# Down projection of six of eight FFN groups from seven half-size products, and one staging of the next x in place of two

### What is the reference?

```python
D_MODEL, D_FF = 2048, 5632
h = rmsnorm(x, norm_mix_g)
x = x + concat([multiscale_pool(...), spatial_gating(...)]) @ w_out   # of h @ w_in
h = rmsnorm(x, norm_xattn_g)
x = x + memory_cross_attention(h, rmsnorm(mem, norm_mem_g), w_q, w_k, w_v, w_o)
h = rmsnorm(x, norm_ffn_g)
x = x + (silu(h @ w_gate) * (h @ w_up)) @ w_down
return rmsnorm(x, final_norm_g)
```

### What was edited?

The hidden chunks are grouped anew for each pass: 12, 12, 8, 12 in the first, 12, 12, 12, 8 in the second. Groups 0 to 2 of either pass take their down projection from seven half-size products: per panel, the 2x2 blocks are two tiles of tokens by odd and even hidden chunks, and even and odd hidden chunks by the two 128-column halves. The sums of hidden blocks are made as each up panel ends, the sums of weight blocks on the panel before; each product's share is added to x by DVE. The last group of each pass stays plain. The next x is staged once, beside the last group of the first pass, where it is squared and scaled from the same tile; its norm's sum over chunks moves into the second pass. The scratch of the dynamic DMA goes from 8192 to 4096, and the buffer of weight block sums from six places to five.

```diff
-FF_GROUPS = [(0, 8), (8, 12), (20, 12), (32, 12)]
-LAST = len(FF_GROUPS) - 1
+FF_GROUPS = [[(0, 12), (12, 12), (24, 8), (32, 12)], [(0, 12), (12, 12), (24, 12), (36, 8)]]
+LAST = 3
+HALVED = [(0, 1, 2), (0, 1, 2)]
...
 PRODUCTS = (2, 5, 4, 1, 3, 7, 6)
+FIRST_DOWN = (5, 2, 1, 4, 3, 7, 6)
...
+def downs_of(p, gi):
+    return [("down", p, gi, i) for i in range(8)] if gi in HALVED[p] else []
+PRODUCT_PANELS = [[what for gi in range(LAST + 1) for what in products_of(p, gi) + downs_of(p, gi)]
+                  for p in range(NPASS)]
...
-        wx = sb("wx", [128, 2, 3, HALF, 128], BF16)
+        wx = sb("wx", [128, 5, HALF, 128], BF16)
+        hs = sb("hs", [128, NHID // 2, T], BF16)
...
+        early_sums = xring[:, :, :].rearrange("p c n -> p (c n)").bitcast(BF16).rearrange("p (c n) -> p c n", c=8)
+        mix_sums = [r[:, :].bitcast(BF16).rearrange("p (c n) -> p c n", c=2) for r in rmix]
+        H_SUM = {1: [hs[:, k, :] for k in range(6)], 2: [early_sums[:, k, :] for k in range(6)],
+                 5: [early_sums[:, 6, :], early_sums[:, 7, :], mix_sums[0][:, 0, :], mix_sums[0][:, 1, :],
+                     mix_sums[1][:, 0, :], mix_sums[1][:, 1, :]]}
...
+        def moving(what, m, k):
+            if what[0] != "down":
+                return MOVING[m][:, k, :]
+            if m in H_SUM:
+                return H_SUM[m][k]
+            t, h = {3: (0, 0), 7: (0, 1), 6: (1, 0), 4: (1, 1)}[m]
+            return hid[t][:, 2 * k + h, :]
...
+        def halves(what):
+            return FF_GROUPS[what[1]][what[2]][1] // 2 if what[0] == "down" else HALF
...
+            if what[0] == "down":
+                w = w.rearrange("p (k h n) -> p k h n", h=2, n=PW)
+                return w[:, :, 0, 0:128], w[:, :, 0, 128:256], w[:, :, 1, 0:128], w[:, :, 1, 128:256]
...
-            for n in range(32, 96):
+            sp.wait_ge(*summed.at("panel", SLOT_OF["down", 0, HALVED[0][-1], 7][0]))
+            for n in range(32, 64):
...
+                    stat("mix", p, t)
+                    stat_tok("mix", p, t)
...
+                    w = stationary(p, n, m, j)
+                    for k in range(nk):
+                        if what[0] == "down" and what[3] == 0:
+                            q = FF_GROUPS[p][what[2]][0] // 2 + k
+                            if m in (3, 4):
+                                pe.wait_ge(*hid_done(p, m - 3, 2 * q + m - 3))
+                            else:
+                                pe.wait_ge(*hid_sums.at(p, q, m))
+                        mm = pe.matmul(ps[:, banks.bank[("made", p) + what + (r,)], :], lhsT=w[:, k, :],
+                                       rhs=moving(what, m, k), start=(opens and k == 0),
+                                       stop=(k == nk - 1 and m in (7, 6, 1)), skip_group_check=True)
+                    mm.then_inc(*summed.tick("product", p, *what, m))
...
-                    for name, q in products_of(gi):
-                        n = PRODUCT_PANELS.index((name, q))
-                        _, j = panel(p, name, q)
+                    for what in products_of(p, gi) + downs_of(p, gi):
+                        n = PRODUCT_PANELS[p].index(what)
+                        _, j = panel(p, *what)
                         landed(j)
-                        for m in PRODUCTS:
-                            product(name, q, n, m)
+                        for m in (FIRST_DOWN if what[0] == "down" and what[3] == 0 else PRODUCTS):
+                            product(what, n, m)
                         close(j)
+                    if gi in HALVED[p]:
+                        continue
...
-                for gi, (f0, nf) in enumerate(FF_GROUPS):
...
-                    for name, q in products_of(gi):
-                        n = PRODUCT_PANELS.index((name, q))
-                        act.wait_ge(*summed.at("product", p, name, q, 2))
+                    for what in products_of(p, gi) + downs_of(p, gi):
+                        n = PRODUCT_PANELS[p].index(what)
+                        act.wait_ge(*summed.at("product", p, *what, 2))
                         if n >= 2:
-                            act.wait_ge(*dve_out.at("made", p, *PRODUCT_PANELS[n - 2], 1))
-                        act.activation(out=chain[n % 2], in_=psum("made", p, name, q, 0), func=AF.Copy
-                                       ).then_inc(*act_out.tick("second", p, name, q))
-                        if name == "up":
+                            act.wait_ge(*dve_out.at("made", p, *PRODUCT_PANELS[p][n - 2], 1))
+                        act.activation(out=chain[n % 2], in_=psum("made", p, *what, 0), func=AF.Copy
+                                       ).then_inc(*act_out.tick("second", p, *what))
+                        if what[0] != "gate":
...
-                    if p == 0 and gi in SUMS_AFTER:
-                        for r in range(2):
-                            act.wait_ge(*dve_out.at("made", p, *products_of(gi)[-1], r))
-                        first = 32 + 16 * SUMS_AFTER.index(gi)
-                        for n in range(first, first + 16):
-                            _, _, tt, c = STAGED[n]
-                            act.wait_ge(*xst_land[n % 4].at(n))
-                            square(xst[n % 4], T, "mix", 1, tt, c)
-                        act.wait_ge(*sq_added.at("mix", 1, tt, c))
-                    if p == 0 and gi == SUMS_AFTER[-1]:
-                        for tt in range(2):
-                            act.wait_ge(*summed.at("stok", "mix", 1, tt))
...
-                                n = 64 + nn
+                                n = 32 + nn
                                 _, _, tt, c = STAGED[n]
                                 act.wait_ge(*xst_land[n % 4].at(n))
+                                square(xst[n % 4], T, "mix", 1, tt, c)
                                 to_h("mix", G_MIX, 1, tt, c, xst[n % 4])
...
+                def sum_hid(q, m):
+                    f0 = [f for f, nf in FF_GROUPS[p] if f <= 2 * q][-1]
+                    k = q - f0 // 2
+                    h11, h12, h21, h22 = [hid[t][:, 2 * k + h, :] for t in range(2) for h in range(2)]
+                    done = [dve_out.at("up", p, t, h) if q == 0 else
+                            dve_out.at("made", p, "up", q, t) if t == h else dve_out.at("crossed", p, "up", q, t == 0)
+                            for t in range(2) for h in range(2)]
+                    first, second, out, op = {1: (0, 3, H_SUM[1][k], ALU.add), 2: (2, 3, H_SUM[2][k], ALU.add),
+                                              5: (0, 1, H_SUM[5][k], ALU.add), 6: (2, 0, h21, ALU.subtract),
+                                              7: (1, 3, h12, ALU.subtract)}[m]
+                    for b in (first, second):
+                        dve.wait_ge(*done[b])
+                    block = (h11, h12, h21, h22)
+                    dve.tensor_tensor(out=out, in0=block[first], in1=block[second], op=op
+                                      ).then_inc(*hid_sums.tick(p, q, m))
...
+                def down_out(gi, i):
+                    what = ("down", p, gi, i)
+                    n = PRODUCT_PANELS[p].index(what)
+                    ahead = n + 1 if n + 1 < len(PRODUCT_PANELS[p]) else None
+                    y = chain[n % 2]
+                    def added(t, cc, src, *key):
+                        oc = 2 * i + cc
+                        dve.wait_ge(*(dve_out.at("dn", p, gi - 1, t, oc) if gi else dve_out.at("pv", p, t, oc)))
+                        dve.tensor_tensor(out=xR[:, t, oc, :], in0=src, in1=xR[:, t, oc, :], op=ALU.add
+                                          ).then_inc(*dve_out.tick(*key))
+                    def crossed(t):
+                        dve.wait_ge(*summed.at("product", p, *what, 4 if t else 3))
+                        added(t, 1 - t, psum("made", p, *what, 1 - t), "crossed", p, *what, t == 0)
+                        dve_out.mark("dn", p, gi, t, 2 * i + 1 - t)
+                    def first_less():
+                        dve.wait_ge(*summed.at("product", p, *what, 1))
+                        dve.wait_ge(*dve_out.at("second_fifth", p, *what))
+                        dve.tensor_tensor(out=y, in0=psum("made", p, *what, 2), in1=y, op=ALU.subtract
+                                          ).then_inc(*dve_out.tick("made", p, *what, 2))
+                    weights(ahead, 7)
+                    dve.wait_ge(*summed.at("product", p, *what, 5))
+                    dve.wait_ge(*act_out.at("second", p, *what))
+                    dve.tensor_tensor(out=y, in0=psum("made", p, *what, 1), in1=y, op=ALU.add
+                                      ).then_inc(*dve_out.tick("second_fifth", p, *what))
+                    weights(ahead, 4)
+                    if i == 0:
+                        first_less()
+                        crossed(1)
+                        weights(ahead, 1)
+                    else:
+                        crossed(1)
+                        weights(ahead, 1)
```

(135 more changed lines are left out.)

20 lines of the change are left out of this document (5 added, 15 removed).

### What did one profiled run look like?

One profiled execution on the slowest core, in us unless ns is written; L12 is line 12 of the kernel. 1 busy time (PEld: TensorE's weight loads), 2 busy tenths in 40 slices (PEclk: granted clock), 3 DMA queues, 4 the chain that ended last, 5 costly groups with the idle time before them and its releaser, 6 DMA issues.

```text
span 2685.3 us, 37253 instructions; the slowest of 8 cores (2671.7 to 2685.3 us)
## 1 busy us (share of the span) xinstructions
PE 2625.6 (98%) x12926; PEld 1250.1 (47%) x12926; DVE 1383.3 (52%) x2190; ACT 560.9 (21%) x1062; POOL 149.4 (6%) x274
## 2 busy tenths in 40 slices
PE   6999999999999999999999999999999999999997
PEld 2565545534444444444444444444444444444443
DVE  4644333576465455445544653359455435525546
ACT  4301334321011111111153013442101001101112
POOL 2000000000000000000000000000000000000001
PEclk9999999999999999999999999999999999999999
DMA  9899977744544654554489336215364354445434
GB/s 235 136 147 167 197 179 169 183 98 78 102 88 74 142 93 88 114 110 84 82 185 242 72 75 154 101 46 96 63 110 81 73 93 84 83 75 94 87 70 142
DMA packets 67508, 308.32 MB, mean 115 GB/s; under 512 B 7552, under 2 KB 9728, under 8 KB 45312
## 3 DMA queue, kind: packets, MB, share of 16 engines
q0 software_dynamic: 40976, 243.84, 49.1%
q1 hardware_dynamic: 26352, 62.09, 7.2%
HBM read 494.68 MB, written 26.74 MB: 194 GB/s over the span
## 4 chain that ended last, share of the span: by engine, by line
PE 94%; DMA 3%; DVE 1%; issue 1%; POOL 0%; ACT 0%; DVEq 0%; ACTq 0%; POOLq 0%; SPq 0%
PE ps L840 38%; PE ps L886 22%; PE ps L650 16%; PE ps L781 4%; PE ps L671 4%; PE ps L804 4%; PE ps L860 2%; PE ps L601 1%; DMA wsl<-w_v 1%; PE ps L629 1%; PE ps L617 1%; DMA wsl<-w_u 1%; DVE xT L1179 1%; DMA wsl<-w_o 0%; PE ps L641 0%
## 5 line engine op out<-in xcount | busy, mean ns | idle before, releaser
L886 PE MATMUL ps<-ym,wsl 128*128 128x512 bf16 x2816 | 609.6, 379 | 0.0
L886 PEld LDWEIGHTS ps<-ym,wsl 128*128 128x128 bf16 x2816 | 275.6, 98 | 332.6 <-issue 1.1
L1526 DVE TENSOR_TENSOR xT<-ps,xT 128x512 f32<-128x512 f32 x256 | 177.0, 691 | 350.3 <-PE ps L886 350.1
L840 PE MATMUL ps<-hT,wsl 128*128 128x512 bf16 x1344 | 317.5, 379 | 0.6 <-DVE ym L1473 0.6
L840 PE MATMUL ps<-hx,wsl 128*128 128x512 bf16 x1344 | 303.8, 379 | 0.0
L840 PE MATMUL ps<-hT,wx 128*128 128x512 bf16 x1344 | 303.8, 379 | 0.0
L650 PE MATMUL ps<-hT,wsl 128*128 128x512 bf16 x1024 | 224.4, 380 | 0.0
L650 PE MATMUL ps<-ym,wsl 128*128 128x512 bf16 x1024 | 222.0, 379 | 0.0
L1099 ACT ACTIVATE ym<-ps 128x512 f32<-128x512 f32 x84 | 50.1, 597 | 750.3 <-PE ps L840 727.3
L840 PEld LDWEIGHTS ps<-hT,wsl 128*128 128x128 bf16 x1344 | 131.4, 98 | 159.4 <-issue 1.3
L840 PEld LDWEIGHTS ps<-hx,wsl 128*128 128x128 bf16 x1344 | 131.5, 98 | 158.6
(11 more groups left out here) (160 smaller groups left out, 2199.4 us busy)
## 6 DMA issues: line engine op xcount, KB each, us to landing
wsl<-w_gate POOLq DMA_DIRECT2D x44, 1024.0 KB, 8.0
wsl<-w_up POOLq DMA_DIRECT2D x44, 1024.0 KB, 7.9
wsl<-w_down POOLq DMA_DIRECT2D x48, 768.0 KB, 6.4
xst<-x SPq DMA_DIRECT2D x128, 256.0 KB, 5.6
wsl<-w_out POOLq DMA_DIRECT2D x16, 1024.0 KB, 10.2
y<-xT SPq DMA_DIRECT2D x32, 512.0 KB, 9.7
xT<-x POOLq DMA_DIRECT2D x16, 512.0 KB, 34.5
wsl<-w_v POOLq DMA_DIRECT2D x8, 1024.0 KB, 14.6
```

Source lines behind the costliest of these rows:

```text
L840: mm = pe.matmul(ps[:, banks.bank["made", p, name, q, r], :], lhsT=w[:, k, :], rhs=MOVING[m][:, k, :], start=(opens and k == 0), stop=(k = ...
L886: m = pe.matmul(ps[:, b, :], lhsT=w[:, k * PW + cc * 128:k * PW + (cc + 1) * 128], rhs=hid[t][:, k, :], start=(k == 0), stop=(k == nf - 1))
L1526: dve.tensor_tensor(out=xR[:, t, oc, :], in0=psum("dn", p, gi, t, oc), in1=xR[:, t, oc, :], op=ALU.add).then_inc(*dve_out.tick("dn", p, gi ...
```

### How fast was the old version?

| what | value |
|---|---|
| median of 3 runs | 2685.38 us (2682.41 to 2958.06) |
| profiled execution, its own time | 2686.86 us |
| its span, slowest core (core 1) | 2685.3 us; cores 2671.7 to 2685.3 |
| granted TensorE clock | 0.994 to 0.997 of full speed on all cores |
| busy: PE, DVE, ACT, POOL | 2625.6 us (98%), 1383.3 (52%), 560.9 (21%), 149.4 (6%) |
| chain of waits, share of the span | PE 94%, DMA 3%, DVE 1%, issue 1% |
| of it, by line | PE L840 (half-size products) 38%, L886 (down) 22%, L650 16% |

### What was predicted before the run?

TensorE was taken to bound the kernel where the change acts. 2685.4 us less 58.7 for saved matmuls, plus 1.5 (12-chunk starts), 7 (8-chunk group) and 4 (end), gave 2639, rounded up to 2640 us; range 2628 to 2660 us.

### Faster or slower?

The edit saved 1.5% of the run time.

The changed kernel takes 0.985 of the time of the one before (95% interval 0.9822 to 0.9879): about 2645 us against 2685.47 us, 40 us less. The profiled execution took 2642.08 us, with a span of 2640.5 us on its slowest core, against 2685.3 us. Some executions of either kernel were disturbed by a lower clock on one die; the ratio leaves them out.

The account below looks back on a forecast made before the run.

Parts of the forecast that it names:

- PE bounds the mixer, and the products save 58.7 us: Feed-forward part: its chain of waits holds only TensorE's matmuls, so 272 fewer of them save 58.7 us.
- Staging x once is worth nothing in time: Second staging of x: it lies beside TensorE, so dropping it gains nothing in time.
- The 12-chunk groups hide the new work of DVE (VectorE), bar 0.3 us at each of five starts, 1.5 us in all: 12-chunk down panels: 7.3 us of VectorE hide behind 9.1 us of matmuls; five group starts cost 1.5 us.
- the feared way to a slower kernel: Down panels: VectorE's full durations plus 0.44 us waits four times a panel give back 65 us, 2698 us; slower: 0.03.
- In the 8-chunk group DVE's own work of 6.6 to 6.7 us a panel sets the pace, and 7 us are given back: First pass's 8-chunk group: VectorE outlasts 6.0 us of matmuls a panel; about 55.5 us against 48.3, 7 us back.
- At the end DVE falls 4 us behind, all of it exposed: Second pass's last six outputs: VectorE needs about 2.4 us each against 1.73 us, adding 4 us.

### Why the total came out inside the range, and three of its terms did not hold

The main cause of the 40 us is the 272 matmuls that seven half-size products save, 272 x 0.2158 us = 58.7 us, in a kernel where PE (TensorE) has no idle time in the channel mixer. That is shown from both sides: weight loads fell from 12926 to 12654 and a halved 12-chunk group takes 73.5 us in place of 82.9, and with all down projections plain again, and the new groups and the single staging kept, the kernel took 1.0004 of the time before (0.999 to 1.0019). The forecast was 2640 us, in a range of 2628 to 2660; the measured ratio of 0.985 gives 2645.

Point by point:

- **PE bounds the mixer, and the products save 58.7 us.** Right, but for the 8-chunk group below. All eight cores show it, stage by stage.
- **Staging x once is worth nothing in time.** Right as far as the stages tell, as no kernel changed the staging alone. Its norm's sums moved from the first pass's mixer to behind it, 3.4 us out and 3.8 us in.
- **The 12-chunk groups hide the new work of DVE (VectorE), bar 0.3 us at each of five starts, 1.5 us in all.** DVE's work is hidden (62 of 73.5 us busy). The term was mis-sized: these five groups lose 1.0 to 1.3 us each, about 5.3 us. At its start a group waits for the last hidden block: an addition, a multiplication and a sum come one behind the other on DVE once the last up product has ended. In the second group of the first pass PE stood 0.71 us there and 0.23 us within the first panel, and next to nothing in the seven panels behind. So the feared way to a slower kernel, with DVE taking its full durations and waiting for PE four times a panel (10.0 us a 12-chunk panel, 2698 us in all), did not come: those panels take 9.1 us, as their 42 matmuls do.
- **In the 8-chunk group DVE's own work of 6.6 to 6.7 us a panel sets the pace, and 7 us are given back.** The panel took 6.68 us and the group gave back 8.4 us (56.7 against 48.3), so that it lost 1.4 us against the plain form. The step that failed is the reason, and that 6.68 us meets the forecast is partly luck: DVE's work alone is 6.46 us. The rest is a hand-over. The last product of a panel goes into a bank that DVE must first empty, which takes 1.18 us, and only one product of 0.86 us covers that. With the weight sums cut to a quarter the group fell only to 55.2 us; with the last product sent to another bank, 53.8; with both, 52.4. The group's start, at which PE waits for the sums of the hidden blocks and loses 2.1 us, was in the forecast; most of what came on top lies in its last panel, which took 7.54 us, as DVE makes in it the larger weight sums (1024 elements in place of 512) of the gate projection behind.
- **At the end DVE falls 4 us behind, all of it exposed.** That half was right, if by two errors that cancel: DVE needs 2.52 us an output and not 2.4, against 1.73 us of matmuls, and that over five outputs and not six, 4.0 us. With 0.4 us more behind the first tile's norm PE waits 5.99 us for its last sums in place of 1.61. But the end takes 6.8 us longer (26.3 against 19.5). The missing term is the clock: after that wait PE's last four matmuls ran at a granted clock of 0.50 and took 2.05 and 1.91 us where they had taken 1.10 and 1.02, and the scalings behind them started 1.6 us later for it. The remaining 0.8 us lie behind those, among the last scalings and stores, and were not followed up. With the scalings cut to a quarter of their width the wait was 2.0 us and the end took 20.7 us on four cores; on the four where the clock fell all the same it took 21.7 to 22.1. The shorter last group is what brings this, and not its products: with all down projections plain and the new groups kept, the end took 26.4 to 27.0 us.

The page "TensorE: Matmul & The Clock Gate" of the Trainium skill, in "Part 1: The HAM clock gate", says that PE falls back from 2.4 to 1.2 GHz when it has been idle. The trace agrees: the granted clock was 1.00 up to the last down matmul and had fallen to 0.50 before the wait of 5.99 us was over.

Taken together 3.8 us were missing in the 12-chunk groups, 1.4 in the 8-chunk group and 2.8 at the end: 8 us less gain than forecast, 38 in place of 46. The measured ratio's 40 us have an interval of 32 to 48. The profiled spans differ by 44.8 us since the slowest core also reached the mixer 7.0 us sooner (561.2 against 568.2 us), so that it is luck that the span of 2640.5 us lies next to the forecast. Those 7.0 us are scatter, as far as can be told, and not the change: the code there is the same but for a smaller DMA scratch, and with the same code the last core got there at 560.7 to 568.8 us over six other kernels, in the one with every down projection plain at 566.9. The smaller scratch was not tried by itself.

### What carries over to other kernels?

Count the matmuls that are saved as time only where PE is full, and then look at each group's shortest product. A hand-over (the end of a product's matmuls, its eviction by another engine, the next matmul into the same bank) took 1.18 us here, so one product of four matmuls (0.86 us) does not cover it, however little work the other engine has; at 12 chunks a product has six matmuls (1.29 us), and PE lost next to nothing between panels. Seven products for eight paid at 12 chunks (9.4 of 10.4 us) and cost 1.4 us at 8. When groups are put in another order, look at what the last one hid: here a shorter last group made the end 6.8 us longer, by DVE work that nothing hides and by the low clock behind it.

### What did the hardware show that was not expected?

- A DVE operation of 512 float32 lasts 0.69 us, but the next starts 0.60 us after it; a bfloat16 addition of 512 elements 0.42 us, 0.34 to the next. Adding up durations would have put DVE at 7.6 us a panel (5 x 0.42 + 8 x 0.69), not 6.46. The page "VectorE: DVE Perf Modes" of the Trainium skill, in "The perf-mode tier table", has the addition of two tensors run twice as fast in bfloat16 as in float32 where all are in SBUF, the on-chip memory for tiles. This case agrees: 1024 bfloat16 in 0.68 us, 512 float32 in 0.69 us, both from SBUF.
- The clock after a short wait is not the same on all cores. With the last scalings cut to a quarter of their width, after 2.0 us of waiting four float32 matmuls ran in 1.10 and 1.02 us on one core and in 1.40 and 1.91 us on another of the same execution.
